# Forgetting attention: scores of two heads on the row halves, the decay as an added bias, one division on GpSimd

### What does this kernel compute?

```python
q = rms_norm(heads(q), q_gain)
k = rms_norm(heads(k), k_gain)
log_f = jax.nn.log_sigmoid((f_logit + b_f).astype(jnp.float32))
c = jnp.cumsum(log_f, axis=1).transpose(0, 2, 1)
...
s = jnp.einsum('bhqd,bhkd->bhqk', qb, k).astype(jnp.float32) * scale
s = s + cb[..., :, None] - c[:, :, None, :]
s = jnp.where(k_pos[None, :] <= q_pos[:, None], s, NEG_INF)
p = jax.nn.softmax(s, axis=-1)
return jnp.einsum('bhqk,bhkd->bhqd', p.astype(v.dtype), v)
```

### What does the change do?

The scores of an even head use rows 0 to 63 of one tile, those of the odd head rows 64 to 127, and the matmuls of the two heads alternate. The decay no longer goes through the product: it is written to DRAM, read back with one row spread over all 128 partitions (four transfers per head, into one of four buffers), GpSimd adds the causal mask to the last 128 columns of each, and the instruction that takes the maxima adds the result. GpSimd also divides the block of 512 keys. `q` and `kT` take half the space, nothing of them is cleared, and they are normalised in one instruction per tile. Scores have five banks, transposes two in rotation, values one. Three semaphores of another stage are shared by its two layers, with counts that go on.

```diff
-    q = k.work(at, KT, 2, SEQ); at += KT * 2 * SEQ
-    kT = k.work(at, KT, 2, SEQ); at += KT * 2 * SEQ
+    q = k.work(at, KT, SEQ); at += KT * SEQ
+    bias = [k.work(at + i * 4 * SEQ, 4, SEQ) for i in range(2)]; at += KT * SEQ
+    kT = k.work(at, KT, SEQ); at += KT * SEQ
+    bias += [k.work(at + i * 4 * SEQ, 4, SEQ) for i in range(2)]; at += KT * SEQ
...
+    BLOCKS = (((3, 0, 0), (2, 1, 0), (0, 1, 3 * P), (1, 2, 0)), ((3, 3, 0), (2, 4, 0), (0, 4, 3 * P), (1, 2, 0)))
+    FULL = (1, 2, 2, 3)
...
-    start_early = k.psum.base["fox_out"] % NB < 2
+    start_early = k.psum.base["fox_out"] % NB in (0, 3)
...
+        def score(f, p, j):
+            i, bank, b0 = BLOCKS[p][j]
+            K_, r = (i + 1) * P, slice(p * HD, (p + 1) * HD)
+            if j == 3:
+                if f or p:
+                    e.wait_ge(e_s, 4 * (2 * f + p))
+            elif f:
+                e.wait_ge(e_s, 4 * (2 * f - 2 + p) + (1, 3, 3)[j])
+            mm = e.matmul(k.bank[bank][:, b0:b0 + K_], q[r, f, i * P:K_], kT[r, f, 0:K_], start=b0 == 0, stop=True,
+                          skip_group_check=True)
+            if j != 1:
+                mm.then_inc(s_full[p], 1)
+
+        def scores(f):
+            for j in range(3):
+                for p in range(2):
+                    score(f, p, j)
+            score(f, 0, 3)
 
         def turn(n):
-            e.wait_ge(p_s, 4 * n + 4)
-            for j, (bank, pairs, c0, c1) in enumerate(turns):
-                if n:
-                    e.wait_ge(pt_s, 3 * (n - 1) + j + 1)
+            e.wait_ge(p_s, 3 * n + 3)
+            e.wait_ge(first_s, n + 1)
+            for j, (pairs, c0, c1) in enumerate(turns):
+                m = 3 * n + j
+                if m >= 2:
+                    e.wait_ge(pt_s, m - 1)
...
         for n in range(HEADS + 4):
-            if n < HEADS:
-                scores(n)
+            if n < HEADS and n % 2 == 0:
+                scores(n // 2)
             if 0 <= n - 2 < HEADS:
                 turn(n - 2)
+            if n < HEADS and n % 2 == 0:
+                score(n // 2, 1, 3)
             if n >= 4 and n % 2 == 0:
                 values((n - 4) // 2)
...
         def maxima(n):
-            for j, (i, bank, b0, c0) in enumerate(blocks):
-                e.wait_ge(s_full, 3 * n + bank + 1)
+            e.wait_ge(masked_s, n + 1)
+            for j, (i, bank, b0) in enumerate(BLOCKS[n % 2]):
+                e.wait_ge(s_full[n % 2], 3 * (n // 2) + FULL[j])
                 b = k.bank[bank][:, b0:b0 + (i + 1) * P]
-                op = e.tensor_tensor_reduce(b, b, causal[:, (3 - i) * P:4 * P], scale=-1.0, scalar=-NEG, op0=ALU.add, op1=ALU.min,
-                                            accum_out=nm[:, 4 * n + j:4 * n + j + 1])
+                op = e.tensor_tensor_reduce(b, b, bias[n % 4][:, i, (3 - i) * P:4 * P], scale=-1.0, scalar=-NEG, op0=ALU.add,
+                                            op1=ALU.min, accum_out=nm[:, 4 * n + j:4 * n + j + 1])
...
+        def mask(n):
+            e.wait_ge(bias_put[n % 2], 64 * (n // 2 + 1))
+            ends = bias[n % 4][:, :, 3 * P:4 * P]
+            e.tensor_tensor(ends, ends, k.mask_le[:, :].rearrange("p (o n) -> p o n", o=1).to_broadcast([P, 4, P]),
+                            ALU.add).then_inc(masked_s, 1)
+
+        for n in range(4):
+            mask(n)
+        for n in range(HEADS):
+            e.wait_ge(rt_s, n + 1)
+            p = pr[:, n % 3, 0:4 * P]
+            e.tensor_scalar(p, p, rt[:, 4 * n:4 * n + 1], None, ALU.mult).then_inc(first_s, 1)
+            if n + 4 < HEADS:
+                mask(n + 4)
...
+    def spread(sp, n):
+        if n >= 4:
+            sp.wait_ge(max_s, 3 * (n - 3))
+        if n >= 2:
+            sp.wait_ge(masked_s, n - 1)
+        for i in range(4):
+            K_ = (i + 1) * P
+            sp.dma_start(bias[n % 4][:, i, 4 * P - K_:4 * P], decay_rows[n, 0:K_].partition_broadcast(P)).then_inc(bias_put[n % 2], 16)
```

More of the change, by code:

```diff
@@ L917, in build @@
         k.mlp_relu = sem("mlp_relu_ready")
+        k.ffn_tap, k.ffn_conv, k.ffn_silu = (sem("ffn_" + n) for n in ("tap_ready", "conv_ready", "silu_ready"))
         k.sq_added = sem("sq_added")
@@ L1085, in load_weights @@
         copies, _ = k.weights.units[u]
+        if u in k.ahead:
+            k.ahead[u](sp)
         if u in k.hold:
@@ L1864, in stage_fox @@
     nm, tot, rt = k.rs[:, 0:64], k.rs[:, 64:128], k.rs[:, 128:192]
[L1865 to L1874, removed]
+    rsq = k.sq
+    decay_rows = k.nc.dram_tensor("fox_decay_rows", (HEADS, SEQ), F32).ap()
+    zero, f_s, c_s, raw_s, qk_s, masked_s = (k.sem("fox_" + n) for n in (
+        "h_zeroed", "f_logit", "decay_ready", "raw_ready", "qk_ready", "bias_masked"))
+    rt_s, first_s = k.sem("att_reciprocal"), k.sem("att_first_scaled")
+    bias_put = [k.sem(f"fox_bias_put{i}") for i in range(2)]
+    s_full = [k.sem(f"att_scores{p}") for p in range(2)]
+    p_s, t_full, o_full, e_s, pt_s, max_s, o_s = (k.sem("att_" + n) for n in (
+        "p_ready", "turned", "o_full", "exp_done", "pt_ready", "max_ready", "o_read"))
+    BLOCKS = (((3, 0, 0), (2, 1, 0), (0, 1, 3 * P), (1, 2, 0)), ((3, 3, 0), (2, 4, 0), (0, 4, 3 * P), (1, 2, 0)))
+    FULL = (1, 2, 2, 3)
+    turns = ((((0, 0), (0, 1), (0, 2), (0, 3)), 0, 512),
+             (((1, 1), (1, 2), (1, 3), (3, 3)), 512, 1024),
+             (((2, 2), (2, 3)), 1024, 1280))
     put = {0: 0, 1: 512, 3: 896, 2: 1024}
-    at_p = {i: c0 for i, bank, b0, c0 in blocks}
-    start_early = k.psum.base["fox_out"] % NB < 2
+    at_p = {3: 0, 2: 512, 0: 896, 1: 1024}
+    start_early = k.psum.base["fox_out"] % NB in (0, 3)
     T = [k.ring[:, 0:KH, KT + i, 0:hw] for i in range(3)]
@@ L1889, in stage_fox @@
     vsum_s = [weight_steps(k, 1) for n in range(2)]
-    v_raw, v_s, diff_s, causal_s = (k.sem("fox_" + n) for n in ("v_added", "v_scaled", "difference_kept", "causal_made"))
+    v_raw, v_s, diff_s, kept_s = (k.sem("fox_" + n) for n in ("v_added", "v_scaled", "difference_kept", "decay_kept"))
     def v_col(n, quarter):
@@ L1937, in pe @@
             was_read(e, k, g)
-        e.wait_ge(qk_s, 3 * KT)
-        e.wait_ge(c_put, 32)
-        def scores(n):
-            for j, (i, bank, b0, c0) in enumerate(blocks):
-                K_ = (i + 1) * P
-                if n:
[L1945 to L1950, removed]
-        def turn(n):
-            e.wait_ge(p_s, 4 * n + 4)
-            for j, (bank, pairs, c0, c1) in enumerate(turns):
-                if n:
-                    e.wait_ge(pt_s, 3 * (n - 1) + j + 1)
+        e.wait_ge(qk_s, 2 * KT)
+        def score(f, p, j):
[15 more added lines that the diff above has]
+            score(f, 0, 3)
+        def turn(n):
+            e.wait_ge(p_s, 3 * n + 3)
[4 more added lines that the diff above has]
+                    e.wait_ge(pt_s, m - 1)
                 for d, (kb, i) in enumerate(pairs):
-                    mm = e.transpose(k.bank[bank][:, d * P:(d + 1) * P],
+                    mm = e.transpose(k.bank[6 + m % 2][:, d * P:(d + 1) * P],
                                      pr[:, n % 3, at_p[i] + kb * P:at_p[i] + (kb + 1) * P], k.ident[:, :])
@@ L1965, in values @@
                 e.wait_ge(v_s, 16)
-            if f >= 2:
-                e.wait_ge(o_s, f - 1)
+            if f:
+                e.wait_ge(o_s, f)
             for kb in range(4):
@@ L1970, in values @@
                     h = 2 * f + p
-                    mm = e.matmul(k.bank[6 + f % 2][p * HD:(p + 1) * HD, kb * P:SEQ], v[:, kb, h * HD:(h + 1) * HD],
+                    mm = e.matmul(k.bank[5][p * HD:(p + 1) * HD, kb * P:SEQ], v[:, kb, h * HD:(h + 1) * HD],
                                   pT[:, h % 3, put[kb]:put[kb] + SEQ - kb * P], start=kb == 0, stop=kb == 3,
@@ L2012, in need @@
         def need(e, t):
-            e.wait_ge(qk_s, t + 1 if t < KT else KT + 2 * (t - KT + 1))
+            e.wait_ge(qk_s, t + 1)
         for n in range(NQ):
@@ L2018, in act @@
             keep_first(e, k, f"fox_qk{n}", 0, tq, hw)
[L2019 to L2023, removed]
             if n:
@@ L2052, in exps @@
         def exps(n):
-            for j, (i, bank, b0, c0) in enumerate(blocks):
-                K_ = (i + 1) * P
-                e.wait_ge(max_s, 3 * n + bank + 1)
+            for j, (i, bank, b0) in enumerate(BLOCKS[n % 2]):
+                K_, c0 = (i + 1) * P, at_p[i]
+                e.wait_ge(max_s, 3 * n + FULL[j])
                 if n >= 3:
@@ L2065, in copies @@
                     e.wait_ge(o_full, (n - 3) // 2 + 1)
-                e.copy(pT[:, n % 3, c0:c1], k.bank[bank][:, 0:c1 - c0]).then_inc(pt_s, 1)
-        e.wait_ge(qk_s, 3 * KT)
+                e.copy(pT[:, n % 3, c0:c1], k.bank[6 + (3 * n + j) % 2][:, 0:c1 - c0]).then_inc(pt_s, 1)
+        e.wait_ge(qk_s, 2 * KT)
         for n in range(HEADS + 2):
@@ L2088, in decay @@
             e.tensor_tensor_scan(c[0:HEADS, :], az[0:HEADS, :], zf[0:HEADS, :], 0.0, ALU.mult, ALU.add).then_inc(c_s, 1)
-            e.wait_ge(zero, 4)
```

(56 more changed lines are left out.)

### What does the profiler show before the change?

How to read it: one execution, slowest core, us unless ns; L and a number is a source line. 1 busy time by engine, 2 the same in 40 slices (tenths; PEclk the granted TensorE clock), 3 DMA queues, 4 the chain that set the end, 5 groups by cost and what they waited for, 6 DMA issues and landing times.

```text
span 2889.0 us, 41909 instructions
## 1 busy us (share of the span) xinstructions
PE 2842.4 (98%) x17485; PEld 2424.5 (84%) x17485; DVE 1873.2 (65%) x2656; ACT 755.8 (26%) x1410; POOL 349.6 (12%) x382
## 2 busy tenths in 40 slices
PE   9999999999999999999999999999999999999999
PEld 8888888888678888888788888888888867888888
DVE  5577765466677774554776588888545435888753
ACT  1513410022532430012456621212010373211201
POOL 0312000130003000010033210111110021111101
PEclk9999999999999999999999999999999999999999
DMA  4222131322012313121200032222222100222320
GB/s 144 65 86 98 63 113 59 103 74 88 30 40 78 116 60 117 59 88 48 64 2 4 26 109 88 88 87 82 81 88 88 59 1 30 88 88 88 110 80 29
DMA packets 190054, 209.85 MB, mean 73 GB/s; under 512 B 9524, under 2 KB 182668, under 8 KB 189868
## 3 DMA queue, kind: packets, MB, share of 16 engines
q1 hardware_dynamic: 189676, 207.11, 22.2%
q10 hardware_dynamic: 192, 0.08, 0.0%
HBM read 205.04 MB, written 2.10 MB: 72 GB/s over the span
## 4 chain that ended last, share of the span: by engine, by line
PE 91%; DVE 6%; ACT 2%; issue 1%; POOL 0%; DVEq 0%; ACTq 0%; POOLq 0%
PE pp L277 57%; PE pp L497 9%; PE pp L151 7%; PE pp L275 3%; PE pp L3683 2%; PE pp L2889 1%; DVE arena L360 1%; PE pp L1947 1%; PE pp L2872 1%; PE pp L3660 1%; PE pp L2400 1%; PE pp L3717 1%; PE pp L2843 1%; PE pp L1971 1%; PE pp L1958 1%
## 5 line engine op out<-in xcount | busy, mean ns | idle before, releaser
L277 PE MATMUL pp<-arena 128*128 128x256 f32 (+2 forms) x7952 | 1743.2, 382 | 8.4 <-DVE arena L1579 2.2
L277 PEld LDWEIGHTS pp<-arena 128*128 128x128 f32 x7952 | 1507.6, 190 | 241.7 <-issue 5.8
L497 PE MATMUL pp<-arena 128*128 128x256 f32 x1248 | 269.7, 379 | 0.0
L497 PEld LDWEIGHTS pp<-arena 128*128 128x128 f32 x1248 | 236.7, 190 | 32.8
L372 ACT COPY arena<-pp 128x512 f32<-128x512 f32 (+2 forms) x54 | 31.4, 581 | 680.6 <-PE pp L277 576.9
L151 PE MATMUL pp<-arena 128*128 128x256 f32 (+2 forms) x928 | 206.4, 384 | 1.7 <-DVE arena L1302 1.7
L151 PEld LDWEIGHTS pp<-arena 128*128 128x128 f32 (+1 forms) x928 | 173.7, 188 | 33.0 <-DMA arena<-in_lru_w_in_dram 1.7
L1324 POOL TENSOR_TENSOR sq<-sq 128x512 f32<-128x512 f32 (+2 forms) x41 | 70.3, 1716 | 829.4 <-ACT sq L1315 826.3
L3439 ACT ACTIVATE arena<-arena,par 128x528 f32<-128x528 f32 (+1 forms) x88 | 67.5, 814 | 380.4 <-DVE arena L3471 380.4
L360 DVE TENSOR_TENSOR arena<-arena 128x256 f32<-128x256 f32 (+8 forms) x148 | 153.5, 1056 | 5.6 <-POOL arena L3515 2.4
L3515 POOL TENSOR_TENSOR arena<-arena 128x528 f32<-128x528 f32 (+1 forms) x44 | 70.7, 1607 | 489.0 <-DVE arena L3483 489.0
(11 more groups left out here) (430 smaller groups left out, 3147.6 us busy)
## 6 DMA issues: line engine op xcount, KB each, us to landing
arena<-in_ffn_up_dram SPq DMA_DIRECT2D x44, 1024.0 KB, 5.1
arena<-in_mlp_w_dram SPq DMA_DIRECT2D x40, 1024.0 KB, 6.5
arena<-in_mlp_w_dram SPq DMA_DIRECT2D x48, 512.0 KB, 4.3
arena<-in_ffn_down_dram SPq DMA_DIRECT2D x16, 1408.0 KB, 7.4
arena<-in_fox_w_in_dram SPq DMA_DIRECT2D x12, 1024.0 KB, 5.3
arena<-in_lru_w_in_dram SPq DMA_DIRECT2D x8, 1024.0 KB, 6.6
arena<-in_lru_w_out_dram SPq DMA_DIRECT2D x4, 1024.0 KB, 5.0
arena<-in_fox_w_out_dram SPq DMA_DIRECT2D x4, 1024.0 KB, 5.2
```

The lines of the kernel that those rows point to most:

```text
L277: return pe.matmul(k.pp[seventh(k, name, n, i) % NB][:, j, 0:hw], stationary[i][:, kk, j * P:(j + 1) * P], moving[i][:, kk, :], start=kk = ...
L497: mm = pe.matmul(bank[:, j * GW:(j + 1) * GW], w[:, kk, j * P:(j + 1) * P], x[:, kk, :], start=first and j == 0 and kk == 0, stop=kk == 1, ...
```

### What were the times without the change?

| | |
|---|---|
| time, three runs | 2886.38 us median (2884.45 to 2891.37) |
| profiled execution | 2891.06 us, span 2889.0 us |
| TensorE matmul | 2842.4 us busy (98%) |
| VectorE | 1873.2 us (65%) |
| ScalarE | 755.8 us (26%) |
| GpSimd | 349.6 us (12%) |
| granted TensorE clock, mean | 0.997 |

### What was predicted before the run?

TensorE bounds attention, under 3% of the program; its gain is taken back by a 9.1 us loop of waits against 9.00. Seven periods add about 1 us, small savings return 1 to 3: 2885 us, range 2872 to 2897.

### Did it help?

Change in run time: +0.45%.

The changed kernel took 2902.47 us (median of 6 runs, 2899.28 to 2903.70); the kernel before, on the same chips, 2888.62 us (6 runs). The ratio is 1.0045, with a 95% interval of 1.0035 to 1.0055: slower by 13.9 us, where 2885 was forecast in a range up to 2897. One execution of a later run took 11182 us at a mean granted clock of 0.246, and no ratio counts it.

A forecast was written before the change was run, and what follows sets the result against it.

The forecast's parts named there:

- a gain of TensorE's: In attention, overlapping row halves would cut TensorE's work to some 7.8 us per pair of heads.
- circle of waits: Attention's loop through a pair of heads, from exponentials through copies, transposes and values to next scores: 9.1 us against 9.00.
- the exponentials: First term of the loop through a pair in attention: ScalarE's exponentials take 2.13 us (780.83 to 782.96).
- the two first copies: Terms of the loop through a pair: ScalarE's first copy of transposes, about 0.6 us, counted once for each head.
- the third group and last score: Term of the loop through a pair: TensorE's third group of transposes and the last score block, 0.7 us.
- values: Term of the loop through a pair: TensorE's values matmuls, 2.2 us, standing behind the third group of transposes.
- the second third group: Term of the loop through a pair: the later third group of transposes, ahead of the next scores, 0.25 us.
- the first score until its maximum: Term of the loop through a pair: from the next pair's first score until its maximum starts, 1.16 us.
- seven equal periods: Attention's change was counted as seven periods of 9.1 us against 9.00, giving about +1 us.
- small gains forecast: Clearing of q and k, half the normalising instructions and an earlier output product give back 1 to 3 us.
- strongest way to the other side: ScalarE sets attention's pace without stalls: 7.3 us per pair, kernel near 2873 us; faster by over 0.3% got 0.26.
- GpSimd should fit: In attention GpSimd takes a division and a mask per head, which should fit; VectorE sheds one of four scalings.

### Why the prediction failed

The forecast was 2885 us, no change, because a gain of TensorE's and a new circle of waits would cancel; measured were 2902.47 us, 13.9 us more than before. **The main cause is the circle of waits that comes with the two rotating banks for transposes and the single order of TensorE's queue:** a third group of transposes waits for ScalarE's copy of the first, and the values and the next scores stand behind it. The forecast named this circle and made it 9.1 us per pair of heads, against 9.00 before; it is 9.94 us. With the two banks alone put into the kernel before, a pair took 12.73 us and the kernel 2913.5 us, 25.6 us more. With the changed kernel's order opened (values ahead of the third group, every second third group behind the next pair's first scores) the kernel took 2896.2 us, 8.4 more than before; with all divisions on VectorE besides, 2892.4, 4.5 more.

**The step that failed is the sum of that circle and what it was multiplied by.** Of its terms, the exponentials were put at 2.13 us and took 2.23; the two first copies 0.6 and took 0.64 to 0.65; the third group and last score 0.7 and took 0.99; values 2.2 and took 2.31; the second third group 0.25 and took 0.37; the first score until its maximum 1.16 and took 1.27. The other two, the next head's first groups (0.7) and maximum to exponential (0.8), held. The largest miss, the third group with the last score, was an estimate with no row behind it. Values were put below the 2.30 us that the profile before shows from their start to the next scores (781.61 to 783.91). Exponentials and first score were taken from start to start out of that profile, and grew by 0.1 us each in the new order. 9.14 us became 9.94.

**The forecast counted seven equal periods and left out the start and the end.** Seven times 0.94 us is 6.6 us of the 10.4 by which attention grew. From the first scores to those of the third pair the changed kernel needs 16.5 us where the one before needs 12.9; the next period is 1.4 us longer, four more 0.94 us each, and from the last pair's scores to the output product it takes 21.3 us in place of 19.6. That is 3.6 + 1.4 + 3.8 + 1.7, the 10.4 us but for rounding. At the start TensorE waits 1.8 us for divisions; GpSimd's stands behind a mask that waits 3.6 us for its transfer. With the divisions given to VectorE this wait was gone, and with the transfers left out too, and the third pair's scores came 1.5 and 1.6 us sooner. The granted clock was 0.61 and 0.71 over the two stretches of 5 us around this wait. The 1.7 us of the end are half-clock work too: in the last pair the values took 3.61 us in place of 2.37 and the last score 1.11 in place of 0.70. The forecast has no term for the clock.

**TensorE's own work was put too low.** The row halves overlap as forecast: scores of two heads fell from twice 2.43 us to 3.1. But broken into groups of eight and two, the transposes of a head take 1.09 + 0.44 us in place of 1.25, and a pair is 8.6 us of work, not 7.8. With the order opened as above, VectorE dividing and one transfer of the decay per head, a pair took 8.68 us with TensorE busy in 9.63 of 10 us, and the kernel 2890.4 us, 1.3 more than before. So the strongest way to the other side, 7.3 us per pair at ScalarE's pace, was out of reach for want of room on TensorE. The Trainium skill (TensorEngine Tiling (Array Packing), PSUM Bottleneck) says that tiling quickens TensorE but not the emptying of PSUM. This trace agrees: the scores shrank by 1.7 us a pair, while ScalarE's copy of 128x512 out of PSUM took 0.61 us before and 0.59 after. The wait of 1.5 us for a copy does not come from the row halves: with the two banks alone, on 128 rows, it was 1.64 us.

**"GpSimd should fit" was right for the period in the changed order and wrong behind it.** With the division back on VectorE the kernel took 2904.0 us, no better. With TensorE's order opened, GpSimd's division cost 3.9 us (2896.2 against 2892.4): its queue holds the division behind a mask that waits for a transfer. **The transfers** set no period: without them it stayed at 9.94 us in the changed order and at 8.68 us in the opened one.

**The small gains forecast (1 to 3 us from less clearing and normalising and an earlier start of the output product) do not show.** VectorE saves 7.6 us over the span, but the span outside attention was 2811.5 us before and 2809.0 and 2809.3 us in two profiles after, and it varied from 2805.5 to 2812.7 over all the profiles. The output product waits 0.89 us for its input in both kernels.

**What the profiles do not cover.** The two profiles differ by 8.2 us and the medians by 13.9; 5.6 us stay open. The execution profiled after had the highest mean clock of its series (0.996; the rest 0.994 to 0.995), that profiled before a low one for that kernel (0.997; runs beside the experiments had 0.997 to 0.999, and those at 0.999 took 2884 to 2887 us). In both kernels lower clocks go with longer times. That more waits of TensorE bring more half-clock stretches is a reading of this; how many fall in an execution that was not profiled could not be seen, and holding TensorE busy at the start of the changed kernel only moved the drop, with attention at 90.9 us.

### What carries over to other kernels?

When an engine's work is cut, write down the circle of waits through its queue, and give every step in it what a row shows from start to start, the hand-over included; six terms that were 0.05 to 0.3 us short made 0.8 us per period here. A buffer taken from one stage for another (here a third bank for transposes) can put whole instructions of an in-order queue behind a copy: what stands behind the waiting instruction matters more than the wait, and moving it (values, third groups) is cheaper than making it faster. Count the start and the end of a short pipeline by themselves; of 10.4 us lost here 5 to 7 lay there, part of them at half clock.

### What did the runs show of the hardware?

- Matmuls on the two row halves overlap when they alternate: fourteen took 2.42 us, and 3.60 us when the heads followed each other. On all 128 rows eight, the scores of one head, took 2.43 us.
- GpSimd's multiplication of 128x512 by a column took 1.56 to 1.79 us, VectorE's 0.49 us, while a GpSimd copy of 128x256 took 0.40 us. Beside GpSimd, VectorE's own of 128x128 rose from 0.28 to 0.63 us in the mean, and was 0.28 again with the division off GpSimd. The Trainium skill (GPSIMD Engine Reference, Key points) says that the two share their SBUF interfaces and that VectorE contends in some of its modes; the trace agrees with that much.
- One row of DRAM spread over 128 partitions, in transfers of 64 to 256 KB, came at 134 and 138 GB/s over two stretches of 20 us with little else in the queue, and at up to 252 GB/s over 1 us; the transfers of a head, issued together, took 3.8 (64 KB) to 6.8 us (256 KB) to land in the median. Weight loads of 1 MB reached 386 GB/s over 1.5 us in the same program.
- TensorE's granted clock fell (0.61 and 0.71 over the two stretches of 5 us after 755 us) after waits of 2.0 and 1.7 us at the start of attention, and through a third of 1.8. Then it stood at 1.00 for 50 us, with a wait of 1.5 us in each of five periods, and fell again behind the next such wait (0.75 from 815 to 820 us). In the run with VectorE dividing it fell at other places, so what decides it stays open.
